# The last 128 channels of a depthwise convolution as float32 diagonal matmuls on TensorE

**Profiler page.** The page is one execution under the profiler, slowest core; times in us unless marked ns, Lnnn a source line. Parts: engine busy times, 40 slices in busy tenths (PEclk is TensorE's granted clock), DMA queues, the critical chain, the costliest instruction groups (busy, mean ns, idle before and its releaser), DMA issues.

```text
span 2860.9 us, 41638 instructions; the slowest of 8 cores (2831.1 to 2860.9 us)
## 1 busy us (share of the span) xinstructions
PE 2065.9 (72%) x12721; PEld 1118.7 (39%) x12721; DVE 1708.8 (60%) x2933; ACT 1325.7 (46%) x2683; POOL 451.1 (16%) x855
## 2 busy tenths in 40 slices
PE   4537269999376998955634399979585467799985
PEld 2213124445143444332213144456353266654444
DVE  1885939692434958486884785954524332265955
ACT  2244247573344757425343285754333321166844
POOL 3010002230000313010000031320101022222322
PEclk9758569999586999966757599989585656689997
DMA  9999943899740547473554167656465766656776
GB/s 157 178 126 147 141 60 145 175 209 190 97 118 30 175 160 228 169 181 81 133 113 147 54 207 210 224 205 218 80 183 95 186 251 255 257 190 212 218 216 217
DMA packets 134387, 474.74 MB, mean 166 GB/s; under 512 B 15795, under 2 KB 77533, under 8 KB 102787
## 3 DMA queue, kind: packets, MB, share of 16 engines
q1 hardware_dynamic: 68123, 314.74, 34.5%
q0 software_dynamic: 63024, 151.83, 30.0%
q10 hardware_dynamic: 3024, 5.51, 0.6%
HBM read 501.31 MB, written 156.33 MB: 230 GB/s over the span
## 4 chain that ended last, share of the span: by engine, by line
PE 42%; DVE 20%; DMA 15%; issue 12%; ACT 5%; SPq 4%; DVEq 1%; POOL 1%; ACTq 0%; POOLq 0%
PE ps L1128 15%; PE ps L1751 10%; DMA wslot<-wsc 5%; DVE ffn_P_c0t L1897 4%; DMA od_S_cst<-c 4%; PE ps L1146 4%; DVE ffn_P_act L1906 2%; DMA tile<-xp 2%; PE ps L2204 2%; DVE yT_P L1083 2%; DVE ev_P_cc L1536 2%; PE ps L998 1%; PE ps L2086 1%; DVE hT L1047 1%; PE ps L1286 1%
## 5 line engine op out<-in xcount | busy, mean ns | idle before, releaser
L1128 PE MATMUL ps<-hT,wslot 128*128 128x512 bf16 (+1 forms) x4760 | 919.2, 356 | 88.8 <-DMA wslot<-wsc 38.6
L1128 PEld LDWEIGHTS ps<-hT,wslot 128*128 128x128 bf16 x4760 | 443.5, 102 | 550.6 <-issue 116.6
L1536 DVE SCALAR_TENSOR_TENSOR ev_P_cc<-ev_P_ub,cbp,ev_P_cc 128x512 f32<-128x512 f32 x480 | 326.3, 746 | 0.5
L1860 ACT ACTIVATE ffn_P_c0t<-ps,ffnp 128x512 f32<-128x512 f32 x352 | 277.2, 788 | 90.3 <-DVE ffn_P_act L1906 90.1
L1751 PE MATMUL ps<-ffn_P_act,wslot 128*128 128x512 bf16 x1408 | 317.1, 382 | 0.3
L1900 DVE SCALAR_TENSOR_TENSOR ffn_P_c0t<-ffn_P_up,ffnp,ffn_P_c0t 128x512 f32<-128x512 f32 x352 | 264.4, 751 | 38.0 <-DVE ffn_P_c0t L1897 1.8
L1083 DVE TENSOR_TENSOR yT_P<-yT_P,rstd_post 128x512 f32<-128x512 f32 x128 | 86.8, 689 | 308.1 <-ACT rstd_post L1033 308.1
L1897 DVE SCALAR_TENSOR_TENSOR ffn_P_c0t<-ffn_P_up,ffnp,ffn_P_c0t 128x512 f32<-128x512 f32 x352 | 262.6, 746 | 5.2 <-ACT ffn_P_c0t L1860 4.8
L1857 ACT COPY ffn_P_up<-ps 128x512 f32<-128x512 f32 x352 | 206.5, 587 | 8.7 <-PE ps L1128 8.7
L1751 PEld LDWEIGHTS ps<-ffn_P_act,wslot 128*128 128x128 bf16 x1408 | 138.2, 98 | 168.3 <-issue 7.1
L1708 POOL COPY ffn_P_up<-hal 128x4 f32<-128x4 f32 x176 | 88.2, 501 | 535.1 <-ACT sq L1160 377.3
(11 more groups left out here) (334 smaller groups left out, 2892.3 us busy)
## 6 DMA issues: line engine op xcount, KB each, us to landing
wslot<-wsc SPq DMA_DIRECT2D x205, 1024.0 KB, 7.6
s_kv<-c POOLq DMA_DIRECT2D x128, 510.0 KB, 9.6
od_S_cst<-c SPq DMA_DIRECT2D x16, 2048.0 KB, 9.9
wsc<-w_up POOLq DMA_DIRECT2D x20, 1024.0 KB, 122.5
od_S_cst<-c SPq DMA_DIRECT2D x16, 1024.0 KB, 6.4
s_kv<-c POOLq DMA_DIRECT2D x32, 504.0 KB, 8.8
wslot<-wsc SPq DMA_DIRECT2D x20, 768.0 KB, 8.8
wslot<-wsc SPq DMA_DIRECT2D x25, 512.0 KB, 7.1
```

The lines of the kernel that those rows point to most:

```text
L1128: mm = pe.e.matmul(ps[0:M, 0:T], lhsT=w[:, k, col0:col0 + M], rhs=N.hT[:, k, 0:T], start=(k == 0), stop=(k == 7))
L1536: ins = dve.e.scalar_tensor_tensor(out=cc, in0=uj, scalar=N.cbp[:, c, j:j + 1], in1=cc, op0=ALU.mult, op1=ALU.add)
L1860: act.e.activation(out=cd, in_=psv, func=AF.Identity, bias=N.ffnp[:, ch, prow + 3:prow + 4], scale=N.ffnp[:, ch, prow + 2:prow + 3]).then_inc(
```

**Timings so far.**

- time, median of 3 runs (lowest to highest): 2906.95 us (2873.33 to 3000.31)
- profiled execution: its time, and span of its slowest core: 2862.53 us, 2860.9 us
- TensorE (matmul) busy: 2065.9 us, 72%
- VectorE busy: 1708.8 us, 60%
- ScalarE busy: 1325.7 us, 46%
- convolution taps on VectorE in prompt stages (128x512): 480 x about 747 ns
- VectorE's share of the chain that ended last; the taps' line alone: 20%; 2%
- mean granted TensorE clock of the cores: 0.790 to 0.799

**Task.**

```python
B_CONV = 31; B_WIDTH = 512; A_HEADS = 4; A_DK = 64; A_DV = 128   # SEQ = 2048

def causal_dwconv(x, buf, w, b):
    xp = jnp.concatenate([buf.astype(x.dtype), x], axis=1)
    y = lax.conv_general_dilated(xp, w[:, None, :].astype(x.dtype), window_strides=(1,), padding='VALID',
                                 dimension_numbers=('NWC', 'WIO', 'NWC'), feature_group_count=x.shape[-1])
    return y + b.astype(x.dtype), xp[:, -(w.shape[0] - 1):]

def even_mixer(h, gla_s, conv_buf, w_in, w_gate2, b_gate, gla_norm, conv_w, conv_b, ln_g, ln_b, w_out):
...
    o, s_new = gla_scan(q, k, v, log_a, gla_s)
    oa = rmsnorm(o.astype(h.dtype), gla_norm).reshape(Bn, L, A_WIDTH) * jax.nn.silu(r)
    ga, gg = jnp.split(glu, 2, axis=-1)
    u = ga * jax.nn.sigmoid(gg)
    c, buf_new = causal_dwconv(u, conv_buf, conv_w, conv_b)
    c = jax.nn.silu(layernorm(c, ln_g, ln_b))
    y = jnp.concatenate([oa, c], axis=-1) @ w_out
    return y, s_new, buf_new
```

**Patch.** In the prompt's even stages, the taps of channels 384 to 511 leave VectorE. ScalarE scales the float32 identity by the weight of a tap, which gives a 128x128 diagonal matrix (31 in a stage, three buffers), and TensorE multiplies it in float32 with the shifted window of u and adds into one PSUM bank, held over the head steps; two taps follow the four small matmuls of each head step. After the last head step ScalarE copies the bank to the convolution's tile and adds the bias. VectorE keeps three blocks of channels, and its calls of `emit` are scaled by 3/4: 21 taps before the head steps, three in each, 26 behind them. The sample stage is as before.

```diff
--- before.py
+++ after.py
@@ -342,6 +342,7 @@
     A.pos = max(A.pos, last)
     B.at = [A.buf("ev_P_at%d" % i, [128, 128], BF16) for i in range(2)]
     B.sqo, B.rs, B.tmp = A.buf("ev_P_sqo", [128, 512], BF16), A.buf("ev_P_rs", [128, 512]), A.buf("ev_P_tmp", [128, 512])
+    B.diag = [A.buf("ev_P_diag%d" % i, [128, 128]) for i in range(3)]
 
     N.ev["S"] = B = Bufs()
     A.pos = mark
@@ -1312,6 +1313,10 @@
             mm = pe.e.transpose(out=ps[:, n * 128:(n + 1) * 128], in_=B.kh[:, c, t * 128:(t + 1) * 128], identity=N.ident[:])
         mm.then_inc(*up(key))
     heads = even_heads(kind)
+    if isP:
+        held = N.hold(1)
+        N.tap_bank, freed = N.claim(("taps", g), held[0])
+        pe_wait_bank(pe, N, freed)
     pe_even_scores(N, pe, kind, g, 0, 0)
     for n, (t, h) in enumerate(heads):
         c, po = h // 2, (h % 2) * 64
@@ -1340,6 +1345,7 @@
             pe_wait_bank(pe, N, freed)
             pe.e.matmul(pss[po:po + 64, 0:128], lhsT=B.khtok[:, t, c * 128 + po:c * 128 + po + 64], rhs=B.vtok[:, t, h * 128:(h + 1) * 128],
                         start=True, stop=True).then_inc(*up(("S",) + e))
+            pe_taps(N, pe, g, range(2 * n, min(2 * n + 2, 31)))
             for half in head_halves(place, n):
                 pe_half(N, pe, *half)
         else:
@@ -1349,6 +1355,8 @@
                 pe_wait_bank(pe, N, freed)
                 pe.e.matmul(pss[po:po + 64, 0:512], lhsT=B.khtok[:, 0, c * 128 + po:c * 128 + po + 64],
                             rhs=B.vexp[h % 2][:, 4 * blk:4 * blk + 4, :].rearrange("p i v -> p (i v)"), start=True, stop=True).then_inc(*up(("S", h, blk)))
+    if isP:
+        N.release(held)
     if (kind, g) == ("P", 3):
         ps, freed = N.claim("flat")
         pe_wait_bank(pe, N, freed)
@@ -1376,6 +1384,17 @@
            lambda k: (N["dve_even"], ("cat", kind, g, k)) if k < 4 else (N["act_even"], ("cat", kind, g, k)))
 
 
+def pe_taps(N, pe, g, js):
+
+    B = N.ev["P"]
+    pe.wait_ge(N["dve_even"], ("u", "P", g, 3))
+    pe.wait_ge(N["act_even"], ("ub", g))
+    for j in js:
+        pe.wait_ge(N["act_even"], ("diag", g, j))
+        pe.e.matmul(N.tap_bank[:, 0:512], lhsT=B.diag[j % 3][:], rhs=B.ub[:, 3, j:j + 512], start=(j == 0), stop=(j == 30),
+                    skip_group_check=True).then_inc(*N["pe_even"].up(("ptap", g, j)))
+
+
 def pe_even_scores(N, pe, kind, g, t, h):
     B, e = N.ev[kind], (kind, g, t, h)
     c, po, sl = h // 2, (h % 2) * 64, slice(t * 128, (t + 1) * 128)
@@ -1383,6 +1402,15 @@
     pe_wait_bank(pe, N, freed)
     pe.wait_ge(N["dve_even"], ("kt", kind, g, c))
     pe.e.matmul(ps[:, 0:128], lhsT=B.kt[po:po + 64, c, sl], rhs=B.qt[po:po + 64, c, sl], start=True, stop=True).then_inc(*N["pe_even"].up(("A",) + e))
+
+
+def act_diag(N, act, g, js):
+
+    B = N.ev["P"]
+    for j in js:
+        if j >= 3:
+            act.wait_ge(N["pe_even"], ("ptap", g, j - 3))
+        act.e.activation(out=B.diag[j % 3][:], in_=N.ident[:], func=AF.Copy, scale=N.cbp[:, 3, j:j + 1]).then_inc(*N["act_even"].up(("diag", g, j)))
 
 
 def act_halo_in(N, act, g):
@@ -1459,6 +1487,8 @@
         t0, ntl = p0 // 2, min(4, 2 * nt) // 2
         act.e.copy(out=B.khtok[:, t0:t0 + ntl, :], in_=N.bank(key)[:, 0:ntl * 256].rearrange("p (t f) -> p t f", f=256)).then_inc(
             *N.frees(key, "act_even", key))
+    if isP:
+        act_diag(N, act, g, range(3))
     for n, (t, h) in enumerate(even_heads(kind)):
         c, po = h // 2, (h % 2) * 64
         e = (kind, g, t, h)
@@ -1468,8 +1498,13 @@
         if isP:
             act.wait_ge(N["dve_even"], ("S", g, t, h))
             act.e.copy(out=N.Sbf[po:po + 64, c, :], in_=N.S[po:po + 64, c, :]).then_inc(*up(("Sbf",) + e))
+            act_diag(N, act, g, range(3 + 2 * n, min(5 + 2 * n, 31)))
             for half in head_halves(place, n):
                 act_half(N, act, *half)
+    if isP:
+        act.wait_ge(N["pe_even"], ("ptap", g, 30))
+        act.e.activation(out=B.cc[:, 3, :], in_=N.bank(("taps", g))[:], func=AF.Identity, bias=N.cbp[:, 3, 31:32], scale=1.0).then_inc(
+            *N.frees(("taps", g), "act_even", ("cc", kind, g, 3)))
     if (kind, g) == ("P", 3):
         act.wait_ge(N["pe_even"], "flat")
         act.e.copy(out=N.flat[0:30, :], in_=N.bank("flat")[0:30, 0:256]).then_inc(*up(("flat", 0)))
@@ -1493,7 +1528,7 @@
     if not isP:
         act.wait_ge(N["st_sconv"], 15)
     for c in range(4):
-        act.wait_ge(N["dve_even"], ("cc", kind, g, c))
+        act.wait_ge(N["act_even" if isP and c == 3 else "dve_even"], ("cc", kind, g, c))
         act.e.copy(out=B.ccb[:, c, :], in_=B.cc[:, c, :]).then_inc(*up(("ln1", kind, g, c)))
         act.e.activation(out=B.ccs[:, c, :], in_=B.cc[:, c, :], func=AF.Square).then_inc(*up(("ln2", kind, g, c)))
     key = ("ln1", kind, g)
@@ -1523,8 +1558,9 @@
         N, kind, g = self.N, self.kind, self.g
         B, own, up = N.ev[kind], N["dve_even"], N["dve_even"].up
         T = 512 if kind == "P" else 128
-        while self.n < min(upto, 124):
-            j, c = self.n // 4, self.n % 4
+        nc = 3 if kind == "P" else 4
+        while self.n < min(upto * nc // 4, 31 * nc):
+            j, c = self.n // nc, self.n % nc
             self.n += 1
             uj = B.ub[:, c, j:j + T] if kind == "P" else B.ub[:, c, :, j:j + 8]
             cc = B.cc[:, c, :] if kind == "P" else B.cc[:, c, :].rearrange("p (i t) -> p i t", t=8)
```

**After the run.** Run time stayed within half a per cent, down by 0.41%.

The change made the kernel slightly faster: 2853.81 us median (8 runs) against 2866.38 us for the kernel before (8 runs), a ratio of 0.9959 with a 95% interval of 0.9944 to 0.9974, so 0.4% or about 12 us. The forecast was 22 us less, and 2884 us as a time.

What follows compares the result with a forecast made beforehand. VectorE was taken to limit the head steps, with DMA setting how much of 14 us each stage keeps. P0 about 9 us, P1 nothing, P2 3, P3 10: 22 us off 2907, so 2884 us, 2850 to 2915 in 8 of 10 cases.

Steps and rivals of the forecast that it cites:

- the length of a head step: Head steps: from about 3.2 us to 2.6 to 2.7 us, TensorE level with VectorE, clock mostly at 1.0.
- A float32 tap: TensorE in the head steps: one tap takes about 0.9 us at clock 1.0 and 1.9 us at 0.5.
- The feared clock of 0.50: Head steps: clock stays at 0.5, a step takes 4.7 us instead of 3.2, some 55 us in all, so 2960 us.
- what P0 saves by itself: P0's even stage: some 9 us less over 16 head steps, and 5 us behind them from eight taps fewer.
- P0 keeps 9 us: P0: its x load, 12.10 us on the chain, starts earlier and about 9 us are kept, its DMA being full.
- nothing of P1: P1: it waits for the tables, whose last load ends at 389 us, and keeps nothing of its saving.
- P3 keeps 10 us: P3: the sample tile's load (13.76 us) stops the steps at the twelfth; about 10 us are kept.
- P2 keeps 3 us: P2: y and x transposes on TensorE too, and slower stores behind them, leave about 3 us kept.
- the time itself: Whole kernel: 22 us less than 2907 us, so 2884 us, with 0.85 chance of lying within 2%.

**Why the prediction was right about the head step and wrong about what is kept.**

**The main cause.** The change made every head step that does not wait for a transfer 0.6 to 0.7 us shorter, but most of that is given back at transfers, because the DMA engines are full. In the first half of the kernel the attention tables of P1 share them with GpSimd's weight casts: the kernel reaches P1's head steps 14.9 us earlier and the last table matmul only 2.3 us earlier. With the casts moved behind the tables, in both kernels, the same change brought that matmul 27 us earlier and was worth 1.1% of the time instead of 0.4%. In P2 and P3 the x and y tiles share the engines with the cache copies: from P2's head steps to the sample stage's the change saved 3.4 us (319.2 and 315.8 us), and 23 us (307.6 and 284.6 us) when the copies were moved out of these head steps.

**Right: the length of a head step.** A head step of P0 took about 3.2 us before. The forecast was 2.6 to 2.7 us, with VectorE and TensorE level and the granted clock mostly at 1.0. The trace shows 2.57 us, VectorE busy for 3.93 of 4.00 us, TensorE for all of them, clock 1.00. A float32 tap was put at 0.9 us and took 0.96 us: four records, two taps, span 1.92 us on the chain. The Trainium skill, page "FP8 and Floating Point Precision", section "TensorE Precision Notes", says that true float32 takes four passes through the array. In this trace eight bf16 matmuls of 512 columns take 1.73 us on the chain, 0.216 us each, so four passes are 0.87 us as an estimate from that page and this row; the measured tap took 0.09 us more, and no run shows what that is. The feared clock of 0.50, which would have made a step 4.7 us, came only behind waits for tiles in P2 and P3 (mean clock 0.71 from 1425 to 1445 us).

**Nearly right: what P0 saves by itself.** 9 us in the head steps and 5 us behind them were forecast. P0's x load begins 12.3 us earlier, and P1's head steps 14.9 us earlier.

**Wrong: P0 keeps 9 us.** The forecast counted 9 us of P0 as kept to the end, and nothing of P1, which waits for its attention tables. For P0's part to pass through, the table loads would have to end earlier when P1 starts earlier. Their end is tied to the weight casts instead, which GpSimd issued before 240 us in both kernels. The loads started 13.6 us earlier (274.44 and 288.00 us), but the last one, 2 KB, landed within 1 us of the old time, having taken 31.87 us instead of 13.91 us, and TensorE waited 24.6 us for it instead of 10.3 us. By the medians of the cores, 2.3 us of P0 and P1 together were left there. The forecast had even said that P0's DMA was full and that P1 waits for tables; the error was to call only P1's own gain nothing, and not P0's too. The Trainium skill, page "DMA: Bandwidth & Descriptors", section "Queues, rings and completion order", says that a DMA engine takes turns between its queues, one packet at a time. The trace shows both queues served in the same stretch, GpSimd's with 67.8% of the engines' time from 300 to 385 us and SyncE's with 19.5%; it does not show the order of their packets.

**Wrong in size: P3 keeps 10 us.** It kept 3.8 us. The load of the sample tile is issued with the tenth head step, so it was issued 13.7 us earlier than before (1421.06 and 1434.78 us), but it took 20.27 us instead of 13.76 us. It shares the engines with the cache copies: with these moved out of the head steps it took 4.0 us, and P3 then kept 14 us. That it grew because faster head steps issue the same copies closer together is likely, and no run shows it by itself. TensorE waited 11.8 us for it, where it had waited 5.2 us. The forecast moved this transfer along at its old length; it also put the wait in the twelfth head step, where both traces have it behind the thirteenth.

```profile
1448.78 1.08 PE L807 MATMUL ps<-ident,tile 128*128 128x128 f32 x4 [5.16 <-DMA tile<-xs]
```

```profile
1428.38 2.06 DVE L1572 SCALAR_TENSOR_TENSOR ev_P_cc<-ev_P_ub,cbp,ev_P_cc 128x512 f32<-128x512 f32 x3
...
1441.46 1.08 PE L808 MATMUL ps<-ident,tile 128*128 128x128 f32 x4 [11.82 <-DMA tile<-xs]
```

The first line is the kernel before, the other two are the changed kernel: VectorE's last taps ahead of the wait begin at 1428.38 us, and TensorE's transposes of the sample tile at 1441.46 us, behind 11.82 us for the tile.

**P2 keeps 3 us** was nearly right: by the medians of the cores it kept nothing (164.4 us with the change, 164.8 us before). Here the transfers did not get longer (a store of y took 14.6 us before and 13.5 us after); GpSimd's queue alone took 95.8% of the engines' time from 1240 to 1290 us before and 94.8% after, so the same bytes end no earlier. With the cache copies moved, the change saved 9 us in P2.

**Wrong: the time itself.** 2884 us was 22 us taken off 2906.95 us, the median of three runs that lay from 2873 to 3000 us. Eight runs put the kernel before at 2866.38 us, near its profiled execution of 2862.53 us. So 2884 us lay above the kernel before although a gain was forecast; a gain of 22 us from the profiled execution would have been 2841 us. That the measured 2853.81 us lies between the 2850 and 2915 us that were given as a range is in part luck: a baseline 40 us too high and a gain 10 us too large pull in opposite directions.

**Open.** Of the 11.2 us between the spans (median of the cores), 5.5 us lie in stretches that the change does not touch: 1.8 us between the tables and P2, and 3.7 us behind the sample stage's start. No run took these apart, and differences of 2 to 4 us between two traces can be scatter: in a kernel with P0 and P1 unchanged the last table matmul came 4.1 us later than in the kernel before. The change in P0 and P1 alone gave 0.9977 (0.9955 to 0.9999), in P2 and P3 alone 0.9957 (0.9936 to 0.9978); the first is not sharp enough to say whether P0 and P1 give nothing or some 6 us, though over all traces with the old placing of the casts that matmul came at 387.5 to 391.0 us with P0 and P1 changed and at 390.5 to 394.6 us without.

**What to carry to other kernels.**

A stage that is bound by an engine may end at a transfer that was issued long before it and shares the DMA engines with others: before you pass a saving on to the next stage, look at the DMA share there, and ask whether the load that ends it is tied to the stage's own start or to a queue that empties at a fixed time. Do not carry a transfer's length over to a faster schedule when the DMA share is near 1: here one of 13.76 us became 20.27 us and one of 13.91 us became 31.87 us. Work moved to an idle TensorE can go along with a higher clock; here it rose from 0.50 to 1.00 in the head steps, and the step became 2.57 us with both engines full. And subtract a forecast gain from a baseline that the profiled execution supports.

**What the runs showed of the hardware that was not expected.**

- ScalarE took 403 ns on average for a 128x128 float32 diagonal (an activation with a scale for each partition), against 265 ns for its copy of 128x128 float32 from PSUM in the kernel before; two of them in a step still fitted.

```profile
L1413 ACT ACTIVATE ev_P_diag<-ident,cbp 128x128 f32<-128x128 f32 x124 | 48.9, 403 | 45.4 <-PE ps L1394 45.4
```

- A 2 KB load took 31.87 us on the chain beside the casts, and 6.0 us with the casts moved. The changed kernel's last table matmul then came 40 us earlier (388.2 and 348.3 us), which is more than the change itself saved at that point in any pair of kernels (27 us).
